# Expert weight loads of a MoE layer: one queue in order of need instead of two, and one store moved behind a copy

**Profiler page.** How to read it: one execution, slowest core, us unless ns; L and a number is a source line. 1 busy time by engine, 2 the same in 40 slices (tenths; PEclk the granted TensorE clock), 3 DMA queues, 4 the chain that set the end, 5 groups by cost and what they waited for, 6 DMA issues and landing times.

```text
span 1121.6 us, 12724 instructions
## 1 busy us (share of the span) xinstructions
PE 1012.5 (90%) x4414; PEld 506.8 (45%) x4415; DVE 471.5 (42%) x1141; ACT 227.6 (20%) x416; POOL 232.2 (21%) x133
## 2 busy tenths in 40 slices
PE   4798867999899997999989999999999699979983
PEld 2344535777545453444444444444444244434431
DVE  0347857777347663233223333333233133313225
ACT  2124435555500201111111111111111011101101
POOL 1036667000000001122112212222122112112210
PEclk9899888999999998999999999999999899989998
DMA  9914434700300358998999999999999899989433
GB/s 370 398 69 155 161 134 171 327 2 2 120 19 19 145 204 350 328 323 304 359 384 373 334 399 314 403 377 380 384 376 368 323 379 383 349 315 367 145 102 153
DMA packets 55910, 296.37 MB, mean 264 GB/s; under 512 B 12066, under 2 KB 12322, under 8 KB 28834
## 3 DMA queue, kind: packets, MB, share of 16 engines
q1 hardware_dynamic: 31940, 199.02, 44.4%
q10 hardware_dynamic: 8928, 62.92, 13.9%
q0 software_dynamic: 14976, 33.59, 12.0%
HBM read 280.79 MB, written 35.65 MB: 282 GB/s over the span
## 4 chain that ended last, share of the span: by engine, by line
PE 68%; DMA 18%; DVE 8%; ACT 2%; issue 2%; another core or an unknown queue 1%; SPq 0%; ACTq 0%; POOLq 0%; DVEq 0%
PE psum L1094 18%; PE psum L1235 10%; PE psum L1100 7%; PE psum L1070 5%; PE psum L1253 4%; DMA ring<-in_w_up_dram 4%; DMA xres<-in_w_up_dram 4%; PE psum L999 4%; PE psum L1211 3%; PE psum L1011 3%; PE psum L960 3%; PE psum L1023 3%; DVE stat L1388 3%; DMA xm<-h_rows,gidx 3%; DMA cm<-h_rows,gidx 2%
## 5 line engine op out<-in xcount | busy, mean ns | idle before, releaser
L1094 PE MATMUL psum<-ring,lnr 128*128 128x512 f32 x352 | 155.8, 595 | 1.3 <-ACT lnr L832 1.0
L615 POOL DMA_INDIRECT acc_rows<-xm,sidx x52 | 83.0, 1596 | 265.1 <-DVE sidx L1711 231.1
L1235 PE MATMUL psum<-ring,lnr 128*64 128x512 f32 x384 | 132.4, 609 | 3.4 <-DMA xres<-in_w_up_dram 3.4
L1699 DVE SCALAR_TENSOR_TENSOR pmix<-psum,iw,pmix 128x256 f32<-128x256 f32 x52 | 25.1, 484 | 260.5 <-ACT pmix L849 260.5
L1719 DVE TENSOR_TENSOR xm<-psum,joint 128x1024 f32<-128x1024 f32 x52 | 63.7, 1224 | 99.1 <-PE psum L1100 65.3
L832 ACT ACTIVATE lnr<-psum 128x512 f32<-128x512 f32 x104 | 56.4, 595 | 232.9 <-PE psum L1211 221.2
L1094 PEld LDWEIGHTS psum<-ring,lnr 128*128 128x128 f32 x352 | 65.6, 192 | 75.9 <-issue 74.8
L568 POOL TENSOR_TENSOR joint<-ring,joint 128x4096 f32<-128x4096 f32 x8 | 73.0, 9119 | 105.1 <-ACT ring L709 105.1
L849 ACT ACTIVATE pmix<-psum 128x256 f32<-128x256 f32 x52 | 20.0, 384 | 345.7 <-PE psum L1094 209.8
L1100 PE MATMUL psum<-kq,vr 128*128 128x512 f32 x160 | 73.4, 602 | 0.0
L1235 PE MATMUL psum<-joint,lnr 128*64 128x512 f32 x112 | 54.5, 643 | 17.8 <-DMA ring<-in_w_up_dram 17.8
(11 more groups left out here) (252 smaller groups left out, 1443.0 us busy)
## 6 DMA issues: line engine op xcount, KB each, us to landing
ring<-in_w_gate_dram SPq DMA_DIRECT2D x43, 1024.0 KB, 13.6
ring<-in_w_up_dram SPq DMA_DIRECT2D x43, 1024.0 KB, 25.2
kq<-in_w_down_dram ACTq DMA_DIRECT2D x28, 1024.0 KB, 11.1
ring<-in_w_down_dram ACTq DMA_DIRECT2D x20, 1024.0 KB, 11.2
ring<-in_w_mod_dram SPq DMA_DIRECT2D x8, 2048.0 KB, 7.2
joint<-in_w_gate_dram SPq DMA_DIRECT2D x11, 1024.0 KB, 9.3
joint<-in_w_up_dram SPq DMA_DIRECT2D x11, 1024.0 KB, 23.8
xres<-in_w_gate_dram SPq DMA_DIRECT2D x10, 1024.0 KB, 14.1
```

The source lines that it names most:

```text
L615: nc.gpsimd.indirect_dma_start(out=acc_rows[0:rows, :], out_offset=bass.IndirectOffsetOnAxis(ap=sidx[:, i % 2:i % 2 + 1], axis=0), in_=ysb ...
L1094: last = mm(PS[bank].rearrange("p (u f) -> p u f", u=2), lhs(c), w[:, :, c, :], start=(c == 0), stop=(c == DC - 1))
L1235: last = mm(PS[i % 2][r, :].rearrange("p (u f) -> p u f", u=2), x[:, P * c + HALF * h:P * c + HALF * h + HALF], w[h][:, :, c, :], start=(c ...
```

**Timings so far.**

- median of 3 runs: 1125.66 us
- the profiled execution's own time: 1123.69 us
- its span in the profile: 1121.6 us
- TensorE busy: 1012.5 us, 90%
- VectorE busy: 471.5 us, 42%
- ScalarE busy: 227.6 us, 20%
- GpSimd busy: 232.2 us, 21%
- moved by DMA: 296.37 MB, mean 264 GB/s
- SyncE's queue / ScalarE's queue: 199.02 MB / 62.92 MB

**Task.**

```python
scores = sigmoid(xt @ w_router)                 # 512 x 64
idx = top_k(group_limited(scores + bias), 8)    # 8 experts of each row
def expert_block(out, blk):
    tok, wr, e = blk
    rows = xpad[tok]
    y = (silu(rows @ w_gate[e]) * (rows @ w_up[e])) @ w_down[e]   # 1024x256, 1024x256, 256x1024
    return out.at[tok].add(y * wr[:, None])
shared = (silu(xt @ ws_gate) * (xt @ ws_up)) @ ws_down
out = layer_norm(ALPHA * x_mid + g2 * (routed + shared), ln2_g, ln2_b)
```

**Change tried.** SyncE issues all the loads of routed weights from the seventh on in one list. A gate and up load is sorted by the first block that uses it, a down load by that block plus 1.5. Each still waits for its own buffer to be free, so a load can now stand behind the wait of the one ahead of it. ScalarE issues none. The last store of the shared expert's result is issued behind the copies of the first block's rows.

```diff
+        def load_order():
+            first = [min(i for i, blk in enumerate(BLOCKS) if pos in (blk[0][0], blk[1][0])) for pos in LOADS]
+            need = [(first[j], False, j) for j in range(NGU, E)] + [(first[j] + 1.5, True, j) for j in range(NDN, E)]
+            return [(down, j) for _, down, j in sorted(need)]
 ...
-            for j in range(NGU, E):
-                sp.wait_ge(gu_mm, GU_FREED[j] + 1)
-                load_gu(j)
+            for down, j in load_order():
+                if down:
+                    sp.wait_ge(dn_mm, DN_FREED[j] + 1)
+                    load_dn(j)
+                else:
+                    sp.wait_ge(gu_mm, GU_FREED[j] + 1)
+                    load_gu(j)
 ...
-            store_sh(NT - 1)
 ...
             xT_copy(0)
-            def load_dn(j):
-                ex = act.value_load(perm_i[0:1, LOADS[j]:LOADS[j] + 1], min_val=0, max_val=E - 1)
-                act.dma_start(dn_flat[DN_BUF[j]]..., down_v[bass.ds(ex, 1)]...).then_inc(ld_dn[DN_BUF[j]], 16)
-
-            act.wait_ge(perm_done, 1)
+            store_sh(NT - 1)
             for i in range(NB):
                 xT_copy(i + 1)
-                for j in range(NDN, E):
-                    if DN_FREED[j] == i - 2:
-                        act.wait_ge(dn_mm, i - 1)
-                        load_dn(j)
                 act.wait_ge(gu_mm, i + 1)
```

More of the change, by code:

```diff
@@ L834, in _ @@
             xT_copy(0)
-            def load_dn(j):
-                ex = act.value_load(perm_i[0:1, LOADS[j]:LOADS[j] + 1], min_val=0, max_val=E - 1)
-                act.dma_start(dn_flat[DN_BUF[j]].rearrange("p (o n) -> p o n", o=1), down_v[bass.ds(ex, 1)].rearrange("o p n -> p o n")).then_inc(ld_dn[DN_BUF[j]], 16)
-            act.wait_ge(perm_done, 1)
+            store_sh(NT - 1)
             for i in range(NB):
                 xT_copy(i + 1)
-                for j in range(NDN, E):
-                    if DN_FREED[j] == i - 2:
-                        act.wait_ge(dn_mm, i - 1)
-                        load_dn(j)
                 act.wait_ge(gu_mm, i + 1)
```

**Estimate beforehand.** The prediction took TensorE's own products to bound the routed blocks until about 830 us, then the stream of weight bytes. Its terms, 10 + 2 + 3 = 15 us less, gave 1110 us, range 1098 to 1121.

**Outcome.** Run time went down by 1.1%.

The changed kernel takes 1116.20 us (median, 1113.89 to 1118.44), the kernel before 1128.41 us in the same comparison: a ratio of 0.989, 95% interval 0.9866 to 0.9914, so 12.2 us less. The two profiled executions are 1123.69 and 1115.93 us, 7.8 us apart, since the one of before is among the fastest of its kernel. The traces therefore explain 7.8 us directly, and the medians say that the usual difference is larger.

What follows compares the result with a forecast made beforehand.

Steps and rivals of the forecast that it cites:

- What bounds the kernel: Routed blocks: TensorE bound by its own products until about 830 us, then by weights, waiting 21.2 us in all.
- The main cause: Late routed blocks: delaying about 4 MB of early down loads lands starving loads about 11 us earlier, called 10.
- "Once", and kept: Routed stream: the about 11 us come once, not per block; the stream moves up from the start and keeps the gain.
- The early waits vanish and part of the longest stays: Starved blocks: early waits for weights vanish; part of the last and longest, 10.1 us, stays.
- The clock, 2 us: Behind a wait, a paired product took 8.98 instead of 7.04 us; one such stretch fewer gives some 2 us.
- The copies ahead of the store, 3 us: Start of the routed blocks: with copies ahead of the last shared store, the first product starts about 3 us earlier.
- The strongest counter-case: Mid-stream: loads behind a down load's wait idle the stream; 12 us beyond the gain gives 1137 us; chance of slower 0.07.

**Why the prediction was right in size and sign, and which of its steps were not.**

Predicted were 1110 us (1098 to 1121) and faster; measured were 1116.20 us, against 1128.41 of before. The gain was 12.2 us where 15 were summed; another 2.8 us of the distance is the median of before, which was 1125.66 us when the sum was made. The cause of the gain is that late down loads are no longer served ahead of gate and up loads that are due: with the single list only for loads first needed from block 30 of 52 on, the whole gain was there. That the total came out within 3 us is partly luck, since three of the steps below were wrong.

**What bounds the kernel: right.** From about 830 us (block 33) the loads set the pace, and TensorE waited 21.2 us for them before the change. With the single queue only for loads first needed from block 30 on, the kernel took 1116.31 us, and with it only for those before block 30, 1127.48 us. The measured gain is made in the stretch where TensorE waits for weights.

**The main cause: down loads came too early and were served ahead of gate and up loads that were already due. Right in kind, and near in size.** The prediction gave this 10 us, from about 4 MB. In the trace of before 59 down loads had landed whole when block 45 (a paired block that waits for weights) started, after the change 54, with 57 gate and up pairs in both. Counted in pieces, 3.1 MB fewer down bytes had been served ahead of the same pair, and 2.1 MB fewer of gate and up loads that were not yet due, a part that the prediction did not have. At 381 GB/s these are 8 and 5 us (an estimate), and the pair came at 985 instead of 998 us. The queue alone, with the store put back, took 1117.60 against 1126.86 us, 9.3 us less, slower products and a longer end included. That the time of the down loads is a cause, and not the number of queues alone, is shown with both queues kept: with down loads first needed from block 30 on issued only at their first use, the kernel took 1120.64 us against 1126.86. There 4.5 MB fewer down bytes were ahead of that pair and no fewer gate and up bytes, and it came at 987.5 us. Of the remaining 3 us of the queue's gain the traces show 1.5 to 2.5 in that kernel's longer end (55.5 us behind the start of the last gate and up product, against 54.0 with the queue alone and 53.0 after the full change); no run settles the split.

**"Once", and kept: only partly.** The lead at block 45 was 13.0 us, and 8.3 us were left at the last block. Down bytes put off are still to be moved: the last down load landed at 1063.3 us instead of 1047.7, the last gate and up pair at 1057.4 instead of 1058.6. Before the change TensorE began the last block at 1069.4 us, 11 us behind its weights, and after it at 1061.1, 4 us behind. The change spends slack that the end of the list had; it doesn't shorten the stream (a mean of 358.5 against 363 GB/s from 850 to 950 us).

**"The early waits vanish and part of the longest stays": wrong.** The waits for weights went from 21.2 us in four places to 18.5 us in five (blocks 36, 39, 42, 45 and 48). A shorter wait lets TensorE reach the next starved pair sooner, and it waits there. Waits in a bandwidth-bound stretch can't be subtracted one by one.

**The clock, 2 us: missed, with the wrong sign.** The prediction took one slowed paired product fewer. Behind the longer waits (10.1 and 7.7 us before, 5.5, 3.1, 4.0 and 4.0 us after) the granted clock fell for some us to the lower of the two levels (1.2 GHz), behind those of 1.2 to 2.2 us it did not. Here it is in the kernel after, where TensorE had been idle for 4.0 us before 1025.48 us (busy us of each engine, then granted clock, DMA share, GB/s):

```profile
1020.00:1025.00 5.00, 1.44 (x11) 1.02 (x9) 2.40 (x7) 1.08 (x2) 2.18 (x2) 1.00 1.01 424
1025.00:1029.00 4.00, 3.52 (x10) 1.30 (x12) 0.00 (x0) 0.00 (x0) 0.00 (x0) 0.64 0.80 295
```

From block 30 on two paired products took 8.9 and 9.0 us before, and four took 8.8 to 8.9 us after, against 7.1 at full clock. The term is a loss of 3.1 us instead of a gain of 2, since there were more waits of 3 us and over, though shorter ones.

**The copies ahead of the store, 3 us: too large.** The prediction did not look at what else the first product waits for. TensorE had waited 5.1 us for the copies; with them out of the way it waited 3.8 us for the next block's gathered rows. So the first product started 1.45 us earlier, and it ran 8.96 instead of 8.23 us, which left 0.7 us from the second block on. Alone the move measured 1127.34 against 1128.40 us, a ratio of 0.9977 whose interval (0.9950 to 1.0005) holds 1, and 3 us as well: the size is read from the traces and not from the times. On top of the queue its worth stays open, as the intervals overlap.

**What the prediction left out: gathered rows.** With one weight queue fewer beside them, gathers landed after 8.4 to 8.9 us instead of 9.4 to 12.4 (medians, 550 to 850 us), and TensorE was 8.5 us ahead by block 31. Nothing of that could be measured at the end: the kernel with two queues up to block 30, which had lost most of this lead, took 1116.31 us, the one with the lead, but with two queues late, 1127.48.

**The strongest counter-case, loads held up behind the wait of another: it happened and cost nothing that can be measured.** From 450 to 500 us SyncE stood 12.4 us in the waits of down loads, and the engines moved 293 instead of 317 GB/s, 1.2 MB less. The kernel that kept two queues there (316 GB/s) was no faster than the full change, 1116.31 against 1116.20 us. With all down loads issued at their first use, where 272 GB/s were moved in these 50 us and 3.35 MB less up to 550 us, the whole gain was gone (1127.38 us against 1128.40).

**What to carry to other kernels.**

When DMA is saturated, a load in a second, short queue can overtake what waits in the long one (11.8 against 43.7 us here), so a prefetch that is "free" is paid by the load that is due; count what has landed at the moment of a starved block, not the share of DMA. Put loads that compete in one list in order of need, or hold the less urgent ones back, but only where the engines are full: where they have idle time, load as early as buffers allow. A lead won ahead of a bandwidth-bound stretch need not survive it (6.9 us at block 29 came to nothing here), and a lead won by putting bytes off shrinks again towards the end of the list.

**What the runs showed of the hardware that was not expected.**

- The pieces of one load don't land together. With a backlog in SyncE's queue, the 32 counts of a gate and up pair were spread over 39.2 us before and 30.7 us after (medians of entries 40 to 58), so the DMA engine that comes last decides, while the mean share reads 0.98 to 1.02. Of down loads in a queue without backlog the 16 counts were spread over 5.1 us, of the same loads in the backlogged queue over 27.7 us. The Trainium skill, "DMA: Bandwidth & Descriptors", section "Why a DMA increments its semaphore by 16 and not by 1", says that each engine adds its count as its own share of the data lands. The counts above agree. Which engines lag, and why, no view here shows.
- SyncE itself is held while its queue has a backlog: single load issues took up to 9.4 us in the kernel after and up to 6.0 us in the kernel before, where most of those from 430 to 520 us took 0.33 to 0.46 us. Three issues of the kernel after:

```profile
859.58 2.29 SPq L476 DMA_DIRECT2D ring<-in_w_gate_dram  x1
861.97 7.31 SPq L477 DMA_DIRECT2D ring<-in_w_up_dram  x1
...
941.62 9.37 SPq L477 DMA_DIRECT2D joint<-in_w_up_dram  x1
```

- In the kernel before DMA ran a third to a half idle around the end of the longest wait, although TensorE starved until 879 us. SyncE issued nothing from 873 to 888.7 us, as it waited for a buffer to come free. Of the 49 pairs and 48 down loads issued, pieces of 1.6 pairs and 0.6 of a down load were missing at 879 us, and of 0.9 pair at 888 us (the table in stretches of 2 us, columns as above).

```profile
877.00:879.00 2.00, 0.00 (x0) 0.00 (x0) 0.00 (x0) 0.00 (x0) 0.00 (x0) 0.50 0.65 268
879.00:881.00 2.00, 1.95 (x6) 0.81 (x8) 0.00 (x0) 0.00 (x0) 0.00 (x0) 0.50 0.68 197
...
887.00:889.00 2.00, 2.00 (x17) 0.93 (x14) 0.48 (x1) 0.38 (x1) 0.00 (x0) 1.00 0.49 209
```
